# RMS factors that enter after the first product, and down products that lag by two turns, in a two-layer hybrid transformer forward pass

### Which function is being tuned?

```python
def rmsnorm(x, g):
    var = jnp.mean(x * x, axis=-1, keepdims=True)
    return x * lax.rsqrt(var + RMS_EPS) * g

def short_conv_mixer(h, w_in, w_conv, w_out):
    b, c, v = jnp.split(h @ w_in, 3, axis=-1)
    return (b * causal_dwconv(c * v, w_conv)) @ w_out

def conv_ffn(h, w_up, w_conv, w_down):
    g, u = jnp.split(causal_dwconv(h @ w_up, w_conv), 2, axis=-1)
    return (jax.nn.silu(g) * u) @ w_down

x = x + short_conv_mixer(rmsnorm(x, mix_norm[0]), sc_w_in, sc_w_conv, sc_w_out)
x = x + conv_ffn(rmsnorm(x, ffn_norm[0]), ffn_w_up[0], ffn_w_conv[0], ffn_w_down[0])
x = x + moba_attention(rmsnorm(x, mix_norm[1]), moba_w_qkv, moba_w_o)
x = x + conv_ffn(rmsnorm(x, ffn_norm[1]), ffn_w_up[1], ffn_w_conv[1], ffn_w_down[1])
h = rms_norm(rmsnorm(x, final_norm), norm_mix_2)
x = rmsnorm(x, final_norm) + hybrid_mixer(h, ...)
x = x + peer_ffn(rms_norm(x, norm_ffn_2), w_q, sub_keys, u_tab, v_tab)
```

### What does the change do?

At the starts of all stages the first product takes x times the norm's weight, split into high and low, with no factor 1/rms; the square sums are matmuls between its pieces. The factor enters later: in the feed-forward blocks VectorE multiplies both up results by it (one 128x512 operation from PSUM into `copied`, which the convolution then reads), in the short convolution it multiplies the three parts, in attention the cos and sin tables and the copy of the values, and in the expert layer the copy of the scores. The expert layer's normalised features are made during the query product. The matmuls of ones between the stages fall away. The down of turn j-2 now stands behind the ups of turn j, with two buffers for z, and the last two downs run back to back. At the start the parameters and weight chunk 0 are loaded ahead of x, x in two halves, and the constants table after twelve chunks instead of three. The core of the diff:

```diff
...
+    gz = [(z_hi, z_lo), (at(A0, T, dt=F32R), at(A0 + T, T, dt=F32R))]
...
     sq2 = h_f
-    wide_hi, wide_lo = at(O_OT, KD, T, dt=F32R), at(O_OT + KD * T, KD, T, dt=F32R)
+    wide = {i: (h_hi, h_lo) for i in range(4)}
+    wide[4] = at(O_OT, KD, T, dt=F32R), at(O_OT + KD * T, KD, T, dt=F32R)
+    wide[5] = at(A0, KD, T, dt=F32R), at(A0 + KD * T, KD, T, dt=F32R)
+    gain = {i: par_(name, 0, KD) for i, name in enumerate(("mix0", "ffn0", "mix1", "ffn1", "", "ffn2")) if name}
+    gain[4] = g_both
     c_ = Area(O_OT, O_HF)
...
     def up_at(name, per, j, u):
-        return per, CH[name] + u - (1 if j > 0 else 0)
+        return per, CH[name] + u - min(j, 2)
     def down_at(name, per, n, j):
-        return per, CH[name] + (per - 2 if j < n else -1)
+        return per, CH[name] + (per - 3 if j < n else -2 if j == n else -per - 1)
...
+    def sums_pe(pe, i, k):
+        pe.wait_ge(sq_part, 4 * i + k + 1)
+        for j in (2 * k, 2 * k + 1):
+            ins = nc.tensor.matmul(ps[:, 7, 0:T], ones[:, 0:P], sq[:, j, :], start=(j == 0), stop=(j == 7))
+        if k == 3:
+            ins.then_inc(sum_ready, 1)
+    def first_pe(pe, i, slot, out, beside=True):
+        hi_, lo_ = wide[i]
         for k in range(4):
-            pe.wait_ge(sq_part, parts + k + 1)
+            if beside:
+                sums_pe(pe, i, k)
+            pe.wait_ge(wide_split, 4 * i + k + 1)
             for j in (2 * k, 2 * k + 1):
-                ins = nc.tensor.matmul(ps[:, 7, 0:T], ones[:, 0:P], sq[:, j, :], start=(j == 0), stop=(j == 7))
-        ins.then_inc(sum_ready, 1)
-        keep_clock_pe(12, 5)
...
+    def r_tok_pe(pe, n):
+        pe.wait_ge(r_ready, n)
+        for c in range(2):
+            ins = nc.tensor.matmul(ps[:, 3, c:c + 1], rstd[:, c * P:c * P + P], ident[:, 0:1], start=c == 0, stop=c == 1,
+                                   skip_group_check=True)
+        ins.then_inc(rtok_made, 1)
+    def r_tok_act(act, n):
+        act.wait_ge(rtok_made, n)
+        nc.scalar.activation(r_tok[:, :], ps[:, 3, 0:2], ACT.Copy).then_inc(rtok_copied, 1)
+        act.wait_ge(rtok_copied, n)
+    def gated_pe(pe, name, n, ups, body, free, free_base, i):
         def one(st):
             if st.s < n:
                 if st.s >= 2:
                     pe.wait_ge(free, st.lin(1, free_base - 1))
                 for u in range(ups):
-                    up(pe, arrived(pe, st, *up_at(name, ups + 1, st.s, u)), bank(st.mod(2), u),
-                       hwait=hb if st.s == 0 and u == 0 else None)
-            if st.s >= 1:
-                pe.wait_ge(z_ready, st.lin(1, ZB[name]))
+                    slot = arrived(pe, st, *up_at(name, ups + 1, st.s, u))
+                    if st.s == 0 and u == 0:
+                        first_pe(pe, i, slot, bank(0, 0), beside=i > 0)
+                        continue
+                    if st.s == 1 and u == 2:
+                        pe.wait_ge(rms_ready, 1)
+                    up(pe, slot, bank(st.mod(2), u))
+                    if i == 0 and st.s == 0 and u == 1:
+                        for k in range(4):
+                            sums_pe(pe, 0, k)
+            if st.s >= 2:
+                pe.wait_ge(z_ready, st.lin(1, ZB[name] - 1))
                 r = arrived(pe, st, *down_at(name, ups + 1, n, st.s))
-                down(pe, r, (z_hi, z_lo), st.s == 1, st.s == n)
-        steps(pe, None, 0, n, body, one, first=2)
+                down(pe, r, gz[st.mod(2)], st.s == 2, st.s == n + 1)
+        steps(pe, None, 0, n, body, one, first=3)
         one(Step(n))
...
+    def wide_hi_act(act, w, k):
+        for j in (2 * k, 2 * k + 1):
+            nc.scalar.activation(wide[w][0][:, j, :], x[:, j, :], ACT.Copy, scale=gain[w][:, j:j + 1]).then_inc(wide_high, 1)
+    def wide_lo_dve(dve, w, k):
+        hi_, lo_ = wide[w]
+        dve.wait_ge(wide_high, 8 * w + 2 * k + 2)
+        for j in (2 * k, 2 * k + 1):
+            ins = nc.vector.scalar_tensor_tensor(lo_[:, j, :], x[:, j, :], gain[w][:, j:j + 1],
+                                                 hi_[:, j, :].bitcast(F32), ALU.mult, ALU.subtract)
+        ins.then_inc(wide_split, 1)
+    def square_act(act, k):
+        nc.scalar.activation(sq[:, 2 * k:2 * k + 2, :], x[:, 2 * k:2 * k + 2, :], ACT.Square).then_inc(sq_part, 1)
+    def root_act(act, n):
         act.wait_ge(sum_ready, n + 1)
         nc.scalar.activation(norm_t[:, :], ps[:, 7, 0:T], ACT.Sqrt, bias=eps[:, 0:1], scale=1.0 / D).then_inc(rms_ready, 1)
-        if last is not None:
-            walk_act(act, Step(last - 1), 1, 0)
-        if hb is not None:
-            for k in range(4):
-                act.wait_ge(h_tile, 2 * (hb + k + 1))
-                nc.scalar.activation(h_hi[:, 2 * k:2 * k + 2, :], h_f[:, 2 * k:2 * k + 2, :], ACT.Copy)\
-                    .then_inc(hi_part, 1)
...
+    def joint_act(act, i, n, last):
+        for k in range(4):
+            act.wait_ge(x_part, 4 * (i - 1) + k + 1)
+            wide_hi_act(act, i, k)
+            square_act(act, k)
+        walk_act(act, Step(last - 1), 1, 0)
+        root_act(act, n)
+    def joint_dve(dve, i, last):
+        walk_dve(dve, Step(last - 3), 1, 0)
+        residual_add_dve(dve, i - 1, last, 0)
+        residual_add_dve(dve, i - 1, last, 1)
+        wide_lo_dve(dve, i, 0)
+        residual_add_dve(dve, i - 1, last, 2)
+        wide_lo_dve(dve, i, 1)
+        residual_add_dve(dve, i - 1, last, 3)
+        wide_lo_dve(dve, i, 2)
+        wide_lo_dve(dve, i, 3)
+        walk_dve(dve, Step(last - 2), 1, 0)
+        walk_dve(dve, Step(last - 1), 1, 0)
+    def recip_dve(dve, dc, n):
         dve.wait_ge(rms_ready, n + 1)
         dc.link(nc.vector.reciprocal(rstd[:, :], norm_t[:, :]))
-        dst = x if hb is None else h_f
-        if hb:
-            dve.wait_ge(h_part, hb)
...
+    def start_act(act):
+        split_hi(act, Step(0), 1, 0)
+        act.wait_ge(s_par, 16)
+        for k in range(4):
+            act.wait_ge(s_x[k // 2], 16)
+            wide_hi_act(act, 0, k)
+        split_hi(act, Step(1), 1, 0)
+        for k in range(4):
+            square_act(act, k)
+        split_hi(act, Step(2), 1, 0)
+        root_act(act, 0)
+    def start_dve(dve, dc):
+        split_lo(dve, Step(0), 1, 0)
+        dve.wait_ge(s_par, 16)
+        for k in range(4):
+            dve.wait_ge(s_x[k // 2], 16)
+            wide_lo_dve(dve, 0, k)
+        split_lo(dve, Step(1), 1, 0)
+        split_lo(dve, Step(2), 1, 0)
+        recip_dve(dve, dc, 0)
+        dc.link(nc.vector.tensor_tensor(rope_a, rstd, rstd, ALU.mult))
+    def turn_tables_dve(dve, dc):
+        dve.wait_ge(rms_ready, 3)
+        nc.vector.reciprocal(rstd[:, :], norm_t[:, :]).then_inc(r_ready, 1)
+        dve.wait_ge(s_con, 16)
+        dve.wait_ge(r_ready, 1)
+        o = COFF["cos"]
+        both = cons[:, o:o + 2 * T].rearrange("p (a t) -> p a t", a=2)
+        nc.vector.tensor_tensor(both, both, rstd[:, :].unsqueeze(1).broadcast_to([P, 2, T]), ALU.mult)\
+            .then_inc(rope_scaled, 1)
+        dve.wait_ge(rope_scaled, 1)
...
     def split_z(dve, dc, st, name, per, n, last=False):
+        hi_, lo_ = gz[st.mod(2)]
         dve.wait_ge(z_full, st.lin(1, ZB[name] + 1))
-        if st.s >= 1:
+        if st.s >= 2:
             a, b = down_at(name, per, n, st.s)
             dve.wait_ge(chunk_done, st.lin(a, b + 1))
-        dc.link(nc.vector.tensor_copy(z_hi, z_f))
-        nc.vector.tensor_tensor(z_lo, z_f, z_hi.bitcast(F32), ALU.subtract).then_inc(z_ready, 1)
-        if st.s >= 1 and not last:
+        dc.link(nc.vector.tensor_copy(hi_, z_f))
+        nc.vector.tensor_tensor(lo_, z_f, hi_.bitcast(F32), ALU.subtract).then_inc(z_ready, 1)
+        if last:
+            a, b = up_at(name, per, st.s, per - 2)
+        if st.s >= 2:
...
                 dve.wait_ge(z_ready, st.lin(1, ZB[name]))
             par = st.mod(2)
-            cg = conv(dve, dc, conv_g, bank(par, 0), wname, st.lin(3, 0))
-            cu = conv(dve, dc, conv_u, bank(par, 1), wname, st.lin(3, NF * 3))
+            nc.vector.tensor_tensor(copied, ps[:, 4 + 2 * par, :].rearrange("p (a t) -> p a t", a=2),
+                                    rstd[:, :].unsqueeze(1).broadcast_to([P, 2, T]), ALU.mult).then_inc(up_scaled, 1)
+            dve.wait_ge(up_scaled, st.lin(1, sems0 + 1))
+            cg = conv(dve, dc, conv_g, copied[:, 0, :], wname, st.lin(3, 0))
+            cu = conv(dve, dc, conv_u, copied[:, 1, :], wname, st.lin(3, NF * 3))
             g1, u1 = dc.mark(next(cg)), dc.mark(next(cu))
...
+                if u == 1:
+                    dve.wait_ge(c_copied, st.lin(1, 1))
+                    if st.s >= 1:
+                        dve.wait_ge(z_ready, st.lin(1))
+                    dc.mark(nc.vector.tensor_tensor(rope_b, silu_o, rope_a, ALU.mult))
+                    dc.link(nc.vector.tensor_tensor(copied[:, 0, :], bank(par, 0), rstd[:, :], ALU.mult))
             dve.wait_ge(chunk_done, st.lin(a, b + 1))
-            dve.wait_ge(c_copied, st.lin(1, 1))
```

(191 more changed lines are left out.)

37 lines of the change are left out of this document (8 added, 29 removed).

### Where does the old version spend its time?

How to read it: one execution, slowest core, us unless ns; L and a number is a source line. 1 busy time by engine, 2 the same in 40 slices (tenths; PEclk the granted TensorE clock), 3 DMA queues, 4 the chain that set the end, 5 groups by cost and what they waited for, 6 DMA issues and landing times.

```text
span 1854.8 us, 37943 instructions
## 1 busy us (share of the span) xinstructions
PE 1804.1 (97%) x13746; PEld 1685.8 (91%) x13746; DVE 1359.9 (73%) x2435; ACT 873.4 (47%) x1322; POOL 20.5 (1%) x40
## 2 busy tenths in 40 slices
PE   9999999999999999999999999999999999999998
PEld 8999999988999999997899899999999878778886
DVE  5678788855787878355667599977777688885555
ACT  4344334454443465465563454554444344444444
POOL 0000000010000000000100000000000000000000
PEclk9999999999999999999999999999999999999999
DMA  5545654442456545432235345555545455545554
GB/s 208 184 136 180 183 184 153 148 136 69 134 174 189 183 159 205 141 110 69 69 114 182 127 148 170 171 181 171 169 160 169 154 167 177 168 160 184 190 191 136
DMA packets 79852, 292.30 MB, mean 158 GB/s; under 512 B 8912, under 2 KB 9072, under 8 KB 79392
## 3 DMA queue, kind: packets, MB, share of 16 engines
q1 hardware_dynamic: 79056, 287.93, 48.0%
q0 software_dynamic: 720, 3.32, 0.5%
HBM read 290.16 MB, written 1.05 MB: 157 GB/s over the span
## 4 chain that ended last, share of the span: by engine, by line
PE 80%; DVE 15%; ACT 3%; issue 1%; DMA 1%; SPq 0%; DVEq 0%; ACTq 0%
PE ps L499 19%; PE ps L448 18%; PE ps L449 17%; PE ps L450 17%; DVE m L422 4%; PE ps L1828 2%; DVE m L1731 2%; DVE m L1727 1%; PE ps L454 1%; DVE m L603 1%; DMA m<-stream 1%; DVE m L1735 1%; PE ps L540 1%; ACT m L410 1%; PE ps L989 1%
## 5 line engine op out<-in xcount | busy, mean ns | idle before, releaser
L448 PE MATMUL ps<-m,m 128*128 128x256 f32 x3312 | 954.6, 288 | 26.6 <-DVE m L422 11.0
L449 PE MATMUL ps<-m,m 128*128 128x256 f32 x3312 | 938.0, 283 | 0.0
L450 PE MATMUL ps<-m,m 128*128 128x256 f32 x3312 | 937.6, 283 | 0.0
L422 DVE TENSOR_TENSOR m<-m,m 128x1024 fp32r<-128x1024 f32 x542 | 658.1, 1222 | 299.3 <-ACT m L410 297.6
L448 PEld LDWEIGHTS ps<-m,m 128*128 128x128 f32 x3312 | 635.0, 192 | 43.4 <-issue 21.9
L410 ACT ACTIVATE m<-m 128x1024 fp32r<-128x1024 f32 x542 | 570.1, 1052 | 197.4 <-PE ps L450 188.9
L449 PEld LDWEIGHTS ps<-m,m 128*128 128x128 f32 x3312 | 635.7, 192 | 0.8 <-issue 0.2
L450 PEld LDWEIGHTS ps<-m,m 128*128 128x128 f32 x3312 | 635.3, 192 | 0.0
L499 PE MATMUL ps<-m,m 128*128 128x512 f32 x1536 | 364.1, 396 | 2.0 <-DVE m L1926 2.0
L499 PEld LDWEIGHTS ps<-m,m 128*128 128x128 f32 x1536 | 286.8, 188 | 66.1 <-issue 2.1
L1887 ACT ACTIVATE m<-m 128x256 fp32r (+1 forms) x128 | 53.4, 418 | 206.1 <-PE ps L499 198.2
(11 more groups left out here) (250 smaller groups left out, 1162.9 us busy)
## 6 DMA issues: line engine op xcount, KB each, us to landing
m<-stream SPq DMA_DIRECT2D x542, 512.0 KB, 3.3
m<-alibi_t POOLq DMA_DIRECT2D x1, 1536.0 KB, 11.1
m<-con SPq DMA_DIRECT2D x1, 1417.0 KB, 10.5
m<-xT SPq DMA_DIRECT2D x1, 1024.0 KB, 5.0
y<-m SPq DMA_DIRECT2D x4, 256.0 KB, 2.6
m<-wcmpk POOLq DMA_DIRECT2D x1, 512.0 KB, 4.8
m<-wcmpv POOLq DMA_DIRECT2D x1, 512.0 KB, 4.7
m<-fin POOLq DMA_DIRECT2D x1, 512.0 KB, 5.1
```

The lines of the kernel that those rows point to most:

```text
L422: nc.vector.tensor_tensor(w_lo[:, r, :], raw[:, r, :], w_hi[:, r, :].bitcast(F32), ALU.subtract)\
L448: nc.tensor.matmul(out, lhs[0], rhs[0], start=start, stop=False, **kw)
L449: nc.tensor.matmul(out, lhs[0], rhs[1], start=False, stop=False, **kw)
L450: return nc.tensor.matmul(out, lhs[1], rhs[0], start=False, stop=stop, **kw)
```

### What were the times without the change?

| | |
|---|---|
| median of 3 runs | 1858.62 us |
| profiled execution: its time, its span | 1856.62 us, 1854.8 us |
| TensorE busy (matmul) | 1804.1 us, 97% |
| VectorE busy | 1359.9 us, 73% |
| ScalarE busy | 873.4 us, 47% |
| granted TensorE clock, mean | 0.995 of full speed |
| matmul of a split chunk, 128x256, in an unbroken stretch | one starts each 0.12 us |
| VectorE operation on 128x512 in PSUM, L1818 | 684 ns |
| first product of the first stage starts | 17.78 us into the span |
| first chunk of feed-forward 1 ends | about 125.4 us into the span, from the chain of waits |

### Faster or slower?

The kernel now needs 1.5% less time.

The changed kernel takes 1831.46 us (median of 4 runs, 1826.04 to 1833.53) against 1858.8 us beside it (1854.79 to 1861.51): a ratio of 0.9849 with a 95% interval of 0.9833 to 0.9865, so about 27 us won, between 25 and 31 by the interval.

A forecast was written before the change was run, and what follows sets the result against it. TensorE was taken to bound the kernel, with time to win between the stages. Boundaries 18, lag 3 and start 4 us sum to 25 us won, giving 1834 us, range 1824 to 1846.

The forecast's parts named there:

- The boundaries: Between stages: four more boundaries multiply unnormalised features, each winning 4.5 us, 18 us in all.
- the loss after the change: At each changed stage boundary: 5.5 us still lost, from 3.2 us ahead of the third block, plus squares.
- The loss before: At the first stage boundary of the old kernel: about 10 us lost over an unbroken stream.
- The lag: Gated stages: down products two turns behind remove the wait for the last z, about 3 us in all.
- The start: Kernel start, where the first product began at 17.78: an estimated 4 us won, limited by later splits.
- The added VectorE work: Each of 44 feed-forward turns: one more 128x512 operation, nearest 684 ns, fits as VectorE works 7 of 8.5 us.
- The strongest case against: Feed-forward turns: weight splits 0.8 us late in each of 44 cost 35 us, ending at 1869 us; slower 0.05.
- The scaled rotary tables: Rotary stretch, VectorE busy 38.88 of 46.80 us: their late scaling costs a small stall at most.

### Why was the prediction right, and where its terms were off?

**The main cause.** The kernel went from 1858.8 to 1831.46 us (ratio 0.9849, 0.9833 to 0.9865) because the norm's chain (square sums, root, reciprocal, scaling, split) no longer stands between stages. With the factor put behind the first product and the down products left one turn behind, the kernel took 1832.71 us (0.9855), some 5 us of it by a buffer that changed its address; with the down products two turns behind alone, 1851.13 us (0.996). In the traces, the time from the last down product of a stage to the second chunk of the next fell from 53.5 to 31.6 us over the four changed boundaries, by 21.9 us. The two profiled spans differ by 23.1 us: these 21.9, 5.3 by the address and 2.3 at the start and inside the stages, less 6.5 lost in the third block and behind it, where the clock was lower for longer. The time lay inside the predicted range (1824 to 1846, likeliest 1834). The sum behind it, 18 + 3 + 4 = 25 us, held in total while its terms did not.

**The boundaries, forecast 18 us, measured 21.9.** For the loss after the change, 5.5 us a boundary, I took the 3.2 us lost at the one boundary that already multiplied unnormalised features and added the square sums on top. That step was off: there TensorE waits between the four pieces of the first product, and the sums fill those waits. At three boundaries the first chunk with its sums takes 6.7 us without a wait over 0.2 us; with 2.9 us for the chunk itself the loss is 3.8 us, not 5.5. The fourth, ahead of the query product, won 3 us only: TensorE idles 3.52 us until the first square, and the clock is then at its lower level for 3.4 us; with matmuls of ones in that idle time the boundary cost 10.08 instead of 11.46 us. The loss before was off as well: I took the first boundary's 10 us for all four, and the last two lost 10.9 and 11.5. One row I also misread: the product at 122.20 us that I took for the first of its stage was its second piece; the first began at 120.97. The loss taken to the second chunk, which the sum used, was not touched by it: 12.7 us less 2.9 for the chunk is 9.8.

**The lag, forecast 3 us.** With the down products two turns behind, TensorE no longer waits for z, the gated result that they multiply. Alone that won 7.4 us (5 to 10). I had put the waits for z at 3 us from the two largest; with all five, and the restart of the matmul stream behind each, the trace has 4.9, and TensorE reached the third block 6.4 us sooner; the difference stays open. On top of the late factors TensorE was 3.2 us ahead by the third block, half of what it won alone; with both changes there are new waits for weight splits (below). The medians show only 1.3 us, since the third block then ran at a mean clock of 0.97 instead of 0.99 and took 5.6 us longer.

**The start, forecast 4 us, measured 0.5 at the fourth chunk and 1.6 by the end of the first stage,** where the wait for z that the lag removes comes in. The first product starts 6.2 us earlier, at 11.62 instead of 17.78, but the second chunk only 5.3, the third 2.1 and the fourth 0.5. I saw the later splits, but not the later x, nor that the square sums, which stood ahead of the first product before, now stand in the stream behind the second chunk and take 3.3 us of the lead. The root on ScalarE and then the reciprocal on VectorE stand ahead of the split of the fourth chunk: TensorE waits 1.20 us for it. Loaded behind the parameters and a weight chunk, x is first touched at 9.54 us instead of 5.77; TensorE idles 4.21 us, and the clock is at its lower level, half speed, from 9.7 to 16.5 us, over most of the first product, and then up again. With matmuls of ones in that idle time and ahead of the query product, the clock stayed up at both places, the end of the second chunk came 1.67 us earlier, and the kernel took 1826.99 us. The Trainium skill, "TensorE: Matmul & The Clock Gate", section "What's actually happening", says that the slow clock is the default and activity releases it. The trace agrees here, and where the ones were taken out of the kernel before: idle 4.75 us, then a clock of 0.51, and 1862.12 us.

**The added VectorE work fits, but not for nothing.** The strongest case against was that the extra 128x512 operation in each feed-forward turn would push the weight splits behind TensorE's need, by 0.8 us in each of 44 turns. It came true three times: TensorE waits 0.39, 0.76 and 0.78 us for a split early in the two stages, which it does neither in the kernel before nor with the lag alone. VectorE's busy time in the first feed-forward stage rose from 152.48 of 187.70 to 164.40 of 188.90 us. TensorE's time from the second chunk to the last down was 189.1 us before, 186.7 with the lag alone and 188.9 after; in the second such stage 189.5, 186.7 and 188.5. So against the lag alone some 4 us went there, for which the sum had no term; that the added operation causes these waits, and not the changed start of the stage, was not tried apart. The scaled rotary tables cost nothing: TensorE is busy through all 46.70 us of that stretch.

**What no term of the sum had: an address, and the clock.** The last stage ran 5.3 us faster. A new two-float tile moved a z buffer by 32 bytes; that shift alone, in the kernel before, won 5 us (0.9973, 0.9962 to 0.9984), and the changed kernel without it took 1834.62 us. Against that stands the third block, with the same code and 4.1 us slower in the profiled execution, where the clock is at its lower level for 23.8 us against 10.2 in the kernel before. So that the likeliest time came out near is in part luck, with misses on either side.

### What carries over to other kernels?

A norm ahead of a matrix product need not stand in its way: multiply the unnormalised features, let the sums run between the pieces of the first product, and scale where the results are read anyway, if the engine that does it has room (here 24 of 189 us are still free, and three splits came late all the same). Price such a boundary by what fills TensorE there, not by adding its waits and its work. When the trace shows a gain in code that the change did not touch, look at what moved in memory.

### What did the runs show of the hardware?

The address of a small operand can set the pace of a matmul. With z (128x128 float32r) as the loaded weight and 512 columns to multiply, single matmuls start 231 to 235 ns apart from one z buffer and 226 to 227 ns from the same buffer moved by 32 bytes; over 64 chunks of 12 matmuls, at about 6.7 ns each, that is 5.1 us. By the code's layout the buffer began 32 bytes behind a multiple of 64 before and on one after; only this one move was tried, so that 64 is what counts is a guess. The chunks that read the other z buffer, which did not move, kept their pace of 226 to 228 ns. The Trainium skill, "SBUF — State Buffer", section "Operand start alignment", has an operand start at a multiple of its element size; both addresses here do, and they differ in pace.

The granted clock also fell where TensorE did not idle. In the changed kernel it is at its lower level for 6.8 us from 699 us on, in a stretch whose last gap was at 651.75 us. Just before the fall and across it TensorE goes through 32 matmuls of 24 columns each:

```profile
696.38 4.25 PE L1366 MATMUL ps<-m,m 128*128 128x24 f32 x32
```

```profile
698.00:706.00 8.00, 8.00 (x45) 8.00 (x45) 7.16 (x5) 1.83 (x4) 0.98 (x2) 0.58 0.99 341
```

The kernel before ran the same instructions at full clock, the 32 small matmuls from 717.83 us on:

```profile
719.00:727.00 8.00, 8.00 (x70) 8.00 (x70) 8.00 (x7) 3.30 (x4) 1.43 (x3) 1.00 0.96 341
```

A fall inside these 32 matmuls or right behind them, of 3.4 or 6.8 us, came in four of the six experiments' traces and not in the other two. So they go ahead of each of these falls and are not enough for one; what else decides stays open.
